# Moving the SBUF tiles of a two-block transformer kernel to multiples of 64 and 512 bytes

## What was changed

`place` now rounds each tile's size up to 64 bytes instead of 32, and the first tile starts at a multiple of 512 bytes of a partition. `phi` and `plo` are placed behind `alo`, with the other operand and weight tiles, so that all of these start at multiples of 512. The column of weights `wm` goes into `vec` itself, `vec` and `warm` share one tile, and `ones`, which only the first stages read as a matrix, lies in the area that the experts' activations `ea` take later; a single column `unit` stands in for it where a table of ScalarE is loaded ahead of its use. `oh2` and `oheq` keep lying over `phi` and `plo`. The number, the sizes and the order of the matmuls, transfers and splits stay; one 128 x 1 memset is added, and the product of two columns is written in place.

Start addresses in a partition before the change, as the compiled kernel has them: `raw` 16,512, `whi` 32,896, `wlo` 49,280, `ahi` 65,664, `alo` 73,856 (each 128 past a multiple of 512, so on a multiple of 64); `phi` 94,176, `plo` 96,224 and `ea` 98,272 (each 32 past a multiple of 64).

```diff
+LINE = 64
...
-        top = [-(-nc.sbuf_base // 32) * 32]
+        top = [-(-nc.sbuf_base // (8 * LINE)) * 8 * LINE]
...
-            size = -(-size // 32) * 32
+            size = -(-size // LINE) * LINE
...
         ahi = place("ahi", [KT, T], F32R)
         alo = place("alo", [KT, T], F32R)
+        phi = place("phi", [2, T], F32R)
+        plo = place("plo", [2, T], F32R)
+        phi_end = top[0]
         ident = place("ident", [P])
-        ones = place("ones", [P])
-        vec = place("vec", [N_CV])
-        warm = place("warm", [8])
-        wm = place("wm", [KT])
+        fixed = place("fixed", [N_CV + 9])
+        vec = fixed[:, 0:N_CV]
+        warm = fixed[:, N_CV:]
         eps = warm[:, 6:7]
+        unit = warm[:, 8:9]
         small = top[0]
         xt = place("xt", [TB, D])
         pf = place("pf", [2, T])
         aux_end = top[0]
-        phi = place("phi", [2, T], F32R)
-        plo = place("plo", [2, T], F32R)
...
-        aux = [aux_end]
+        aux = [phi_end - 2 * 4 * 2 * T]
         oh2 = place("oh2", [2, P, GT], F16, at=aux)
         oheq = place("oheq", [2, SPLIT, GT], F16, at=aux)
...
         root = place("root", [8, TB], at=a)
+        ones = place("ones", [P], at=a)
         common = a[0]
...
-        mid_weight = lambda k: wm[:, k:k + 1]
+        mid_weight = lambda k: vcol("norm_mid", k)
...
-            A(warm[:, 0:1], ones[:, 0:1], ACT.Sqrt)
+            A(warm[:, 0:1], unit, ACT.Sqrt)
...
             V.memset(eps, EPS)
+            V.memset(unit, 1.0)
...
-            ch(V.tensor_tensor(wm[:, :], vec[:, CV["norm_mid"]:CV["norm_mid"] + KT],
-                               vec[:, CV["attn_norm"]:CV["attn_norm"] + KT], ALU.mult))
+            mid = vec[:, CV["norm_mid"]:CV["norm_mid"] + KT]
+            ch(V.tensor_tensor(mid, mid, vec[:, CV["attn_norm"]:CV["attn_norm"] + KT], ALU.mult))
```

More of the change, by code:

```diff
@@ L159, in program @@
         assert aux[0] <= small + 4 * KT * T
-        aux = [aux_end]
+        aux = [phi_end - 2 * 4 * 2 * T]
         oh2 = place("oh2", [2, P, GT], F16, at=aux)
         oheq = place("oheq", [2, SPLIT, GT], F16, at=aux)
-        assert aux[0] <= top[0]
+        assert aux[0] <= phi_end
         aux = [small]
@@ L1211, in _ @@
             pool_rows(0)
-            A(warm[:, 7:8], ones[:, 0:1], ACT.Sqrt)
+            A(warm[:, 7:8], unit, ACT.Sqrt)
             for p in range(2):
@@ L1335, in _ @@
             hi_for(W_V2)
-            A(warm[:, 2:3], ones[:, 0:1], ACT.Sqrt)
+            A(warm[:, 2:3], unit, ACT.Sqrt)
             for tb in range(TB):
@@ L1453, in _ @@
             hi_for(W_PLEG)
-            A(warm[:, 3:4], ones[:, 0:1], ACT.Sqrt)
+            A(warm[:, 3:4], unit, ACT.Sqrt)
             for tb in range(TB):
@@ L1461, in _ @@
                 hi_for(W_PLEG + n)
-            A(warm[:, 4:5], ones[:, 0:1], ACT.Sigmoid)
+            A(warm[:, 4:5], unit, ACT.Sigmoid)
             act.wait_ge(s["t_r"], 9)
@@ L1476, in _ @@
                     row_squares(7, 2, half_row(xt, 2), half_row(sq_t, 2))
-            A(warm[:, 5:6], ones[:, 0:1], ACT.Sqrt)
+            A(warm[:, 5:6], unit, ACT.Sqrt)
             act.wait_ge(s["t_sq"], 16)
```

## The program it belongs to

```python
def _peer(xn, w_query, sub_keys, expert_down, expert_up):     # one block of tokens
    q = (xb @ w_query).astype(jnp.float32).reshape(t, PEER_HEADS, 2, PEER_HALF)
    ...                                            # top 16 of the pairs of keys: idx, top_s
    gate = jax.nn.softmax(top_s, axis=-1)
    u = expert_down[idx]
    v = expert_up[idx]
    act = jax.nn.gelu(jnp.einsum("td,thkd->thk", xb, u).astype(jnp.float32), approximate=False)
    return jnp.einsum("thk,thkd->td", (gate * act).astype(v.dtype), v)
...
# second block, feed-forward
u = causal_dwconv(h @ w_up[i], conv_w[i], conv_b[i])
x = x + (jax.nn.gelu(u) * (h @ w_gate[i])) @ w_down[i]
```

## Where the time went without the edit

| | |
|---|---|
| median of 3 runs (lowest to highest) | 1329.12 us (1328.85 to 1329.18) |
| span of the profiled execution, from its first to its last instruction | 1327.4 us |
| TensorE (PE) busy | 1310.4 us, 99% |
| VectorE (DVE) busy | 943.1 us, 71% |
| ScalarE (ACT) busy | 725.3 us, 55% |
| mean granted TensorE clock | 0.998 |
| weight tiles up the experts | about 600 to 960 us of the span |

### Its profile

How to read it: one execution, slowest core, us unless ns; L and a number is a source line. 1 busy time by engine, 2 the same in 40 slices (tenths; PEclk the granted TensorE clock), 3 DMA queues, 4 the chain that set the end, 5 groups by cost and what they waited for, 6 DMA issues and landing times. The chain is left out here.

```text
span 1327.4 us, 26387 instructions
## 1 busy us (share of the span) xinstructions
PE 1310.4 (99%) x8853; PEld 1196.9 (90%) x8853; DVE 943.1 (71%) x1766; ACT 725.3 (55%) x1077; POOL 517.7 (39%) x276
## 2 busy tenths in 40 slices
PE   8999999999999999999999999999999999999997
PEld 8999899999999999998888888788789888999986
DVE  6885677999998467766666666666666667676665
ACT  6833557777777743344444444444465446444446
POOL 1010002888887888787787778100000000000000
PEclk9999999999999999999999999999999999999999
DMA  7459554777767766668777778777674335555551
GB/s 257 149 194 383 197 175 154 180 185 184 183 177 186 191 168 153 142 146 216 209 208 211 213 213 209 262 234 228 213 242 162 112 115 183 181 188 183 184 191 64
DMA packets 119325, 253.03 MB, mean 191 GB/s; under 512 B 44336, under 2 KB 60848, under 8 KB 118752
## 3 DMA queue, kind: packets, MB, share of 16 engines
q1 hardware_dynamic: 77232, 229.24, 53.5%
q0 software_dynamic: 42032, 22.99, 10.9%
HBM read 234.23 MB, written 17.96 MB: 190 GB/s over the span
## 5 line engine op out<-in xcount | busy, mean ns | idle before, releaser
L456 DVE TENSOR_TENSOR wlo<-raw,whi 128x1024 fp32r<-128x1024 f32 x412 | 503.1, 1223 | 156.3 <-ACT whi L443 147.5
L443 ACT ACTIVATE whi<-raw 128x1024 fp32r<-128x1024 f32 x412 | 435.1, 1058 | 305.8 <-PE ps L462 292.8
L409 POOL DMA_INDIRECT gates_dense<-gate,spot x256 | 506.1, 1977 | 170.2 <-issue 78.7
L460 PE MATMUL ps<-ahi,whi 128*128 128x256 f32 x1824 | 522.5, 286 | 2.9 <-DVE alo L537 2.6
L461 PE MATMUL ps<-alo,whi 128*128 128x256 f32 x1824 | 515.9, 283 | 0.0
L462 PE MATMUL ps<-ahi,wlo 128*128 128x256 f32 x1824 | 515.7, 283 | 0.0
L460 PEld LDWEIGHTS ps<-ahi,whi 128*128 128x128 f32 x1824 | 349.9, 192 | 7.5 <-issue 5.8
L461 PEld LDWEIGHTS ps<-alo,whi 128*128 128x128 f32 x1824 | 349.4, 192 | 0.9
L462 PEld LDWEIGHTS ps<-ahi,wlo 128*128 128x128 f32 x1824 | 349.4, 192 | 0.0
L460 PE MATMUL ps<-whi,phi 128*128 128x512 f32 x600 | 238.2, 397 | 1.2 <-DVE plo L1854 1.1
L462 PE MATMUL ps<-whi,plo 128*128 128x512 f32 x600 | 237.8, 396 | 0.0
(11 more groups left out here) (367 smaller groups left out, 1088.0 us busy)
## 6 DMA issues: line engine op xcount, KB each, us to landing
raw<-in_wts SPq DMA_DIRECT2D x412, 512.0 KB, 3.7
gates_dense<-pf POOLq DMA_DIRECT2D x4, 4096.0 KB, 30.8
gd<-gates_dense SPq DMA_DIRECT2D x22, 256.0 KB, 4.8
gd<-gates_dense SPq DMA_DIRECT2D x10, 512.0 KB, 5.8
gates_dense<-gate,spot POOLq DMA_INDIRECT x256
cst<-in_c POOLq DMA_DIRECT2D x1, 1216.0 KB, 6.5
xt<-in_x_tok SPq DMA_DIRECT2D x2, 512.0 KB, 4.5
kk<-in_keys POOLq DMA_DIRECT2D x1, 1024.0 KB, 5.2
```

Source lines behind the costliest of these rows:

```text
L409: pl.indirect_dma_start(out=dense, out_offset=bass.IndirectOffsetOnAxis(ap=spot[:, tb, h, k:k + 1], axis=0), in_=gate[:, tb, h, k:k + 1], ...
L443: nc.scalar.activation(whi[:, j, :], raw_tile(j // 2, j % 2), ACT.Copy).then_inc(s["w_hi"], 1)
L456: nc.vector.tensor_tensor(wlo[:, j, :], raw_tile(j // 2, j % 2), whi[:, j, :].bitcast(F32), ALU.subtract).then_inc(s["w_lo"], 1)
L460: nc.tensor.matmul(out_ap, wh, xh, start=first, stop=False, skip_group_check=True)
```

## Measured

The edit hardly moved the run time (+0.3%).

The changed kernel takes 1332.99 us (median of 8 runs, 1331.48 to 1335.22), the kernel before 1329.15 us beside it. The ratio is 1.003, with a 95% interval of 1.0021 to 1.0038: slower by 0.3%, outside the range of 1303 to 1331 us. The profiled execution took 1333.95 us, its span is 1332.1 us (4.7 us more than before), and its mean granted TensorE clock is 0.992 (0.998 before).

The account below looks back on a forecast made before the run. The prediction took TensorE to bound the kernel nearly everywhere; 1329 - 14 = 1315 us, taken as 1316 us for less transfer time in the way up, 8 times in 10 between 1303 and 1331 us.

Parts of the forecast that it names:

- TensorE bounds the kernel and only the distance between matmul starts counts: Whole kernel: TensorE busy 1310.4 us of the span, so faster copies or transfers would be worth almost nothing.
- the stationary operand's address makes the difference of 8 ns: Experts' way up against first output projection: 234.4 against 226 ns per start, put down to `phi` and `plo` lying unaligned.
- the matmuls with 256 moving columns: The 3 x 1824 matmuls with 256 columns: moving their tiles by 384 bytes to a multiple of 512 gains nothing.
- 1800 x 8 ns = 14 us: All matmuls with `phi` or `plo`, 3 x 600, on the path that sets the end: gain of about 14 us.
- a faster way up has a little less time for its transfers: Experts' way up: less time for transfers, the reason for taking 1316 us instead of the sum of 1315 us.
- The rival, that the 8 ns were the stage's own traffic: Way up: no gain, and a collision costing 1800 matmuls 2 ns each gives 1333 us; chance of slower 0.10.

## Afterwards

### Why the prediction was wrong

**The main cause.** The matmuls did get faster, but the way up the experts (128 weight tiles, about 600 to 960 us of the span) then ran into the end of the gates' scatter, the small transfers by which GpSimd fills a dense array in HBM. That cost 17.5 us against a gain of 12.8 us: +4.7 us in the profiled execution, +3.8 us by the medians. With `phi` and `plo` at 64-byte multiples and the last 16 of the 256 scatters left out, the kernel took 1316.4 us; with all scatters, 1332.99 us; the kernel before took 1329.15 us with or without those 16.

**That TensorE bounds the kernel and only the distance between matmul starts counts** was right as a reading of what ended the time before, and too little for what would end it after. TensorE's own waits in the way up were 1.1 us, at its first tile and at its last two, which says that its feeders were in time, not by how much.

**That the stationary operand's address makes the difference of 8 ns** was right. The first output projection (aligned `ahi`, 226 ns from start to start) and the experts' way up (`phi` 32 bytes past a multiple of 64, 234.3 ns) run the same form of matmul, and moving `phi` and `plo` alone to multiples of 64 brought the second to 226.7 ns. That the matmuls with 256 moving columns, whose tiles were at multiples of 64 already, would gain nothing from a multiple of 512 was right too: from the 1200th to the 4900th matmul the two traces stay within 0.06 us of each other.

**The size, 1800 x 8 ns = 14 us,** was near: 12.8 us in the run without the stall (1329.2 - 1316.4). The 1536 matmuls of the experts' way up gave 7.6 ns each, 11.7 us; the 264 of the feed-forward net, in blocks of twelve that started 233.5 ns apart before and 229 after, gave 1.1 us, some 4 ns each, so these were mis-sized by half.

**The step that failed is the one from the gain to the end:** "a faster way up has a little less time for its transfers" was priced at 1 us, with no row behind it, and measured 17.5 us. The gates of the second half of the tokens come through the scatter, and SyncE, which issues all weight transfers in order, waits for the whole scatter ahead of the gates and weights of the 88th up tile. In the trace before, that wait was already 3.9 us long (833.6 to 837.5 us) and cost TensorE 0.1 us: the weights already in place lasted just long enough. In the changed kernel the two ends moved towards each other. TensorE came to the same place 8.1 us earlier, and SyncE reached its wait 7.5 us earlier, at 826.1 us. The last scatter was issued 8.0 us later (839.8 us for 831.8), and SyncE was released 5.4 us later, at 842.9 us. So the wait grew by 12.9 us, to 16.8 us; the weight transfers stand behind it in SyncE's order, ScalarE waited 16.8 us for `raw`, and TensorE idled 14.6 us. The rest of the 17.5 us is nearly all the granted clock of 0.50 behind it: 13 matmuls took 5.7 us where 2.9 us is usual, some 2.8 us more.

**The rival, that the 8 ns were the stage's own traffic** and a collision of the moved tiles would slow each matmul by 2 ns, named 1333 us, nearly the time that was measured. That was luck: the 8 ns went away, and the time was lost in one place.

**Why the scatter does not speed up with the matmuls.** In the way up, GpSimd's issue of a scatter (the 80 from about 615 us on) takes 1.54 us at its shortest and about 2.4 or 2.5 us most of the time. Four lines of the timeline before, GpSimd and VectorE:

```profile
727.67 1.22 DVE L456 TENSOR_TENSOR wlo<-raw,whi 128x1024 fp32r<-128x1024 f32 x1
727.79 2.51 POOL L409 DMA_INDIRECT gates_dense<-gate,spot  x1 [0.30 <-issue]
728.81 0.28 DVE L1850 TENSOR_TENSOR ea<-ea,gd 128x128 f32 x1
730.61 2.50 POOL L409 DMA_INDIRECT gates_dense<-gate,spot  x1 [0.30 <-issue]
```

and the same in the changed kernel:

```profile
728.98 1.22 DVE L459 TENSOR_TENSOR wlo<-raw,whi 128x1024 fp32r<-128x1024 f32 x1
729.20 2.42 POOL L412 DMA_INDIRECT gates_dense<-gate,spot  x1 [0.30 <-issue]
730.11 0.28 DVE L1854 TENSOR_TENSOR ea<-ea,gd 128x128 f32 x1
731.92 2.42 POOL L412 DMA_INDIRECT gates_dense<-gate,spot  x1 [0.30 <-issue]
```

In both, a long issue begins while VectorE subtracts for `wlo` and ends 1.2 us after VectorE's multiply into `ea` (728.81 + 0.28 + 1.21 = 730.30, and 730.11 + 0.28 + 1.23 = 731.62); over the long issues of either trace this distance is 1.21 to 1.22 us in more than nine of ten. The scatter thus falls into step with the tiles, one issue per tile: 2.81 us before, 2.72 us now. The Trainium skill's page "SBUF — State Buffer", section "Who interferes with whom", says that a VectorE instruction with two SBUF inputs contends with a GpSimd instruction that reads SBUF; these rows agree, as far as a trace alone can. In the kernel before, 22 of the last 80 issues were short ones (under 1.7 us), in which the scatter slipped out of step and gained time; in the changed kernel 7 of 80 are. So the issues' mean went from 2.22 to 2.32 us although the tiles came faster. Why it slips less often at the shorter period stays open.

From the first of these 80 issues to the last, 218.0 us passed in the kernel before and 224.0 us in the changed one; the other 2.0 us of the 8.0 were there when they began, about the spread of that moment among the runs. With `phi` and `plo` alone moved it was 226.2 us, and with them alone put back 216.0 us. So it goes with the place of `phi` and `plo`, and not with the new addresses of what the scatter reads. That it does so by way of the matmuls' distance is the likely link, and was not tested apart: ScalarE and VectorE wrote `phi` and `plo` as fast as before (401 and 425 ns for 399 and 426). That VectorE's instructions are what holds the scatter is read from the traces; no run took them away.

### What to carry to other kernels

Before pricing a faster engine, look for every wait that some queue in order makes beside it, and subtract: here SyncE's 3.9 us of waiting for a scatter, which cost TensorE 0.1 us, was the sign that a stage 8 us faster would find its weights behind that wait. A small idle time of the bounding engine says that the others are in time, not that they have time to spare. Where the same matmul form runs in two stages, compare the distance between its starts with the start addresses of its stationary operands: here the 8 ns between an aligned and an unaligned one forecast the 7.6 ns that the move gave.

### What the runs showed of the hardware

- A stationary 128 x 128 fp32r operand that starts 32 bytes past a multiple of 64 costs about 7.6 ns a matmul in the experts' way up (234.3 against 226.7 ns with 512 moving columns), although its weight load is listed as shorter than this distance and as just as long either way (188 ns before, 189 after). Lying 128 past a multiple of 512 or on one made no difference (226.67 ns both).
- A scatter's issue on GpSimd kept in step with VectorE's instructions, 1.54 us when free and 2.4 to 2.5 us in step. With tiles 2.72 us apart instead of 2.81, 80 scatters took 224.0 us instead of 218.0.
- An idle time of 14.6 us on TensorE was followed by about 5.8 us of matmuls at a granted clock of 0.50 (853.4 to 859.1 us), worth some 2.8 us.
